# Expert weights loaded as eight neighbouring rows for each partition, with the normed rows written in that column order

## The chip, the cores and the metric

The kernel runs on one core of one Trainium2 chip. The metric is the device time of one execution in microseconds (us); the median of several runs counts, and a profiled execution gives the trace.

## What is computed

The reference is one layer of a hybrid model for two groups of tokens, 512 sample tokens and 128 prompt tokens of width 1024, all in float32. First comes a mixing part of three branches (retention, attention, a state space) whose sum goes through one output projection and is added to the input; it is not touched by the change. Then comes the part that matters here, a norm with scale and shift, a router, and a mixture of 16 experts with two experts for each token:

```python
x = x + gate1 * (merged @ p['w_out'])
h2 = _rms(x, p['norm2_g']) * (1.0 + scale2) + shift2
x = x + gate2 * _moe(h2, p['w_router'], p['b_router'], p['w_gate'], p['w_up'], p['w_down'])
...
logits = (h @ w_router).astype(jnp.float32) + b_router.astype(jnp.float32)
...
hid = jax.nn.silu(jnp.einsum('bld,edf->blef', h, w_gate)) * jnp.einsum('bld,edf->blef', h, w_up)
return jnp.einsum('blef,efd->bld', hid * combine[..., None], w_down)
```

The router's weights are 1024 x 16, and each expert has a gate and an up matrix of 1024 x 512 and a down matrix of 512 x 1024, 2 MB each. A sum over the 1024 columns of h may be taken in any order, so long as h and the rows of the weights agree in it.

## The kernel before, in words

Every engine has a program written out by hand, and the programs meet through semaphores. SP (SyncE) issues the loads of weights, POOL (GpSimd) the gathers and scatters, TensorE does the products, VectorE (DVE) and ScalarE (ACT) the rest. In the lists of DMA queues, q1 is SP's queue and q0 is POOL's.

**The norm and the router.** The 640 tokens are five tiles of 128 rows, t = 0 to 4, with a token on each partition. TensorE's order is the list `OUT_STEPS` (L557): the output product of a tile in two halves (`project_out`, L1048), the transposes of normed rows (`turn_rows`, L1056, by the helper at L649), and the router's product (`logits`, L1065). VectorE adds the residual (`residual`, L2214 and L2216), takes the root of the mean square (L2223 to L2228) and then writes the normed rows in `normed(t)`: one operation for x times root times scale (L2238) and one that adds the shift (L2239), over 1024 columns, in two halves for tile 4, so 12 operations in all, of which the eight of tiles 0 to 3 are over the full width. The result, NROWS, is what the transposes read, what `stored` writes to a scratch table (L2828), and what `spread` scatters to the experts' slots (L2836, an indirect DMA per tile and choice). The copies of transposed columns (`columns_in`, L2243) and the logits (L2247) follow on VectorE, and then the choice of group and expert (`choose_group`, from L2278) and the places in the slots. VectorE's order is written out: norm of tile 0, residual, norm of tile 1, ... and the last norm, that of tile 4, comes after the routing of the first tiles has begun.

**The experts.** Each expert has 128 slots in a scratch table. There are 13 tiles of 128 slots: single tiles hold one expert; of four experts three tiles are made otherwise, each with 96 rows of an expert of its own and 32 rows of a shared fourth. `MOE_STEPS` is TensorE's order: rows (transposes of a gathered tile, L1112), gate and up (L1129 for single tiles, L1133 for the others), turn (L1150), down (L1169 turns the last). ScalarE and VectorE make the hidden values (L1662, L1669, L2442), and ScalarE stores results (L1677). POOL loads the rows of tile t from the scratch table (L2863 and L2865), two tiles deep, after it has waited for all scatters (`pos_out`).

**The weights.** `WEIGHTS` lists 48 loads, j = 0 to 47, of 2 MB each: gate, up and down for a single tile; four gates, four ups and four downs for the others. They go in turn to a ring of seven homes (`RING`, L316). SP issues load j when the tile that used its home is done (`home_free`, L1321 to L1334); for j = 0 to 5 it waits for earlier stages to free the place, and for j = 6 until all scatters and stores of normed rows have landed (`pos_out`, `h2_out`) and the first tile of rows is free. A home is a tile of 128 partitions. A gate or up matrix comes in as `(k p) c -> p k c`: partition p has the rows p, 128 + p, 256 + p, ..., eight runs of 2 KB. A down matrix has four runs of 4 KB per partition. TensorE takes block k of the matrix with block k of the transposed rows (columns 128 k to 128 k + 127), k = 0 to 7.

The loops of `general_passes` (with `gate_up_in` and `down_in`) serve token counts that do not fit in the slots; they are not executed with these inputs.

Of the kernel before, what the change touches and what calls it, by code (L numbers as in the profile page):

```python
# [8 lines left out]
ALU = mybir.AluOpType  # L9
# [3 lines left out]
P = 128  # L13
D = 1024
KD = D // P
SAMPLE, PROMPT = 512, 128
T = SAMPLE + PROMPT
NT = T // P
# [28 lines left out]
def build(nc, a, STOP=99):  # L47
# [188 lines left out]
    X2 = Region(4 * T).take(NT, D)  # L236
    BCG1 = Region(4 * T + 5120).take(2, D)
    BCSH = Region(4 * T + 7680).take(2, D)
    BCSC = Region(4 * T + 10240).take(2, D)
# [27 lines left out]
    WR = r.take(KD, NE)  # L267
# [48 lines left out]
    RING = len(W_HOME)  # L316
    W_UP = [x.rearrange("p (k c) -> p k c", k=KD) for x in W_HOME]
    W_DOWN = [x.rearrange("p (k c) -> p k c", k=4) for x in W_HOME]
    WG, WU, WD = [W_UP[0], W_UP[3]], [W_UP[1], W_UP[4]], [W_DOWN[2], W_DOWN[5]]
# [66 lines left out]
    route_in, h2_ready, h2_out, zero_out = sem("router_inputs_in"), sem("normed_row_ready"), sem("normed_row_stored"), sem("slots_zeroed")  # L386
    routing, exp_ready, pos_out = sem("routing_stage"), sem("router_exponentials"), sem("rows_in_slots")

    slot_in = [sem(f"expert_weights_in{j}") for j in range(RING)]
# [24 lines left out]
    def engine_tools(eng, step):  # L414

        count = [0]

        def done(ins):
            count[0] += 1
            ins.then_inc(step, 1)
            eng.wait_ge(step, count[0])

        def going(ins):
            count[0] += 1
            ins.then_inc(step, 1)
        return done, going, lambda: count[0]
# [6 lines left out]
    def at_least(eng, s, n):  # L436

        if not isinstance(n, int) or n > 0:
            eng.wait_ge(s, n)
# [185 lines left out]
    def _(pe):  # L625
# [94 lines left out]
        def turn_x(t):  # L720
            pe.wait_ge(xn_ready, t + 1)
            for half in range(2):
                transposes(vec, [X[:, t, P * k:P * k + P] for k in range(4 * half, 4 * half + 4)])

        def begin(_):
            pe.wait_ge(rows_in, 80)
            out = vec.open(pe)
# [515 lines left out]
    def _(sp):  # L1243
# [28 lines left out]
        def load_su(half):  # L1272
            w, _, c0, cols = blocks[SU_BLOCK]
            sp.dma_start(W_SLOTS[slot_of[SU_BLOCK]][:, 4 * half:4 * half + 4, :],
                         w[512 * half:512 * half + 512, c0:c0 + cols].rearrange("(k p) c -> p k c", p=P)).then_inc(su_half_in[half], 16)
# [20 lines left out]
        for t in range(NT):  # L1296
            src = a["x_sample"][0, P * t:P * (t + 1), :] if t < NS else a["x_prompt"][0]
# [4 lines left out]
        while n_loaded[0] < FIRST_LAST_BLOCK:  # L1302
            load_block()
        sp.wait_ge(gates_used, 5)
        sp.dma_start(WR, a["w_router"].rearrange("(k p) e -> p k e", p=P)).then_inc(route_in, 16)
        sp.dma_start(BR, a["b_router"].rearrange("(o e) -> o e", o=1).broadcast_to([P, NE])).then_inc(route_in, 16)
        sp.dma_start(KM, a["k_moe"]).then_inc(route_in, 16)
        load_block()
# [4 lines left out]
        def load_weights(j, e):  # L1313

            which = WEIGHTS[j][0]
            home = (W_DOWN if which == "down" else W_UP)[j % RING]
            src = a[weight_name[which]][0]
            src = src[0] if e is None else src[bass.ds(e, 1)].rearrange("o r c -> (o r) c")
            sp.dma_start(home, src.rearrange("(k p) c -> p k c", p=P)).then_inc(slot_in[j % RING], 16)

        def home_free(j):  # L1321

# [14 lines left out]
        for j, (which, q, last_tile) in enumerate(WEIGHTS):  # L1337
            if q and q not in numbers:
                if not numbers:
                    sp.wait_ge(routing, ORDERED)  # L1340
                numbers[q] = sp.value_load(ORDER_E[0:1, q:q + 1], min_val=0, max_val=NE - 1)
            home_free(j)
            load_weights(j, numbers[q] if q else None)

        def gate_up_in(n, m, e, b):
            at_least(sp, up_full, n - 1)
            sp.dma_start(WG[b], a["w_gate"][0][e].rearrange("(k p) c -> p k c", p=P)).then_inc(slot_in[3 * b], 16)
            sp.dma_start(WU[b], a["w_up"][0][e].rearrange("(k p) c -> p k c", p=P)).then_inc(slot_in[3 * b + 1], 16)

        def down_in(n, m, e, b):  # L1350
            sp.wait_ge(dn1, NTILES + n - 1)
# [27 lines left out]
    def _(act):  # L1379
# [27 lines left out]
        def begin(_):  # L1407
            def squares(part):
                lo, hi = ROOT_PARTS[part]
                act.wait_ge(x_in[part], 16 * (hi - lo))  # L1410
                for t in range(lo, hi):
                    act_done(A(SQ, X[:, t, :], ACT.Square, accum_out=small[:, t:t + 1]))
                act.sem_inc(sq_ready, 1)

            def scaled(part):
                lo, hi = ROOT_PARTS[part]
                act.wait_ge(rms_ready, part + 1)
                for t in range(lo, hi):
                    A(X[:, t, :], X[:, t, :], ACT.Copy, scale=small[:, 16 + t:17 + t]).then_inc(xn_ready, 1)  # L1419

            squares(0)
            squares(1)
            scaled(0)
            act.wait_ge(free_d, 1)
            A(cT, BGC[:, 24:40].rearrange("p (s k) -> p k s", s=2), ACT.Tanh, scale=0.5).then_inc(tanh_c, 1)
            scaled(1)
            sca.k += 4
            modulate(0)
            params(0)
            modulate(1)  # L1430
            for t in range(NT):
                src = pro.take(act)
                pro.give(A(SU[:, t, :], src, ACT.Copy))
                act.wait_ge(free_p, pro.k)
                act.sem_inc(scr, 1)
# [298 lines left out]
    def _(dve):  # L1734
        vec = Bank(0, 4, full_d, free_d, LATE_ROWS)
        done, going, steps_so_far = engine_tools(dve, dve_step)
        V_ = nc.vector
        tt, ts, stt, cp = V_.tensor_tensor, V_.tensor_scalar, V_.scalar_tensor_tensor, V_.tensor_copy
# [123 lines left out]
        def params(hf):  # L1862
# [8 lines left out]
            eighth_turns()  # L1871

        def begin(_):
            cols = Bank(4, 2, full_a, free_a)

# [205 lines left out]
        for t in range(NT):  # L2081
            src = vec.take(dve)
# [12 lines left out]
        for d, t in KV_ORDER:  # L2095
            src = vec.take(dve)
# [10 lines left out]
        for t in range(NT):  # L2107
# [5 lines left out]
            src = vec.take(dve)  # L2113
# [17 lines left out]
        src = vec.take(dve)  # L2131
        vec.give(cp(KTT[:, 0:512], src))
        src = vec.take(dve)
# [4 lines left out]
        for i in range(4 * NT):  # L2138
            t, b = i // 4, i % 4
# [36 lines left out]
        for n in range(2):  # L2176
            ns = slice(512 * n, 512 * n + 512)
            for branch in range(3):
                for t in range(NT):
                    dst, tg = MER[:, t, ns], TG[3 * n + branch][:, t, :]  # L2180
                    src = vec.take(dve)
# [38 lines left out]
        def root(t, sums):  # L2220

            mean, half, y, u = (small[:, b + t:b + t + 1] for b in (8, 32, 16, 24))
            done(ts(mean, sums, 1.0 / D, EPS, ALU.mult, ALU.add))  # L2223
            done(ts(y.bitcast(I32), mean.bitcast(I32), -0.5, float(0x5f3759df), ALU.mult, ALU.add))
            done(ts(half, mean, -0.5, None, ALU.mult))
            for _ in range(3):
                done(ts(u, y, y, half, ALU.mult, ALU.mult))
                done(stt(y, u, 1.5, y, ALU.add, ALU.mult))  # L2228
            return y

        def normed(t):
            s, h = 0 if t < NS else 1, NROWS[:, t, :]
            dve.wait_ge(sq_ready, len(ROOT_PARTS) + t + 1)
            y = root(t, small[:, t:t + 1])
            if t == 0:
                dve.wait_ge(bc_in, 48)
            for cols in (slice(512, D), slice(0, 512)) if t == NT - 1 else (slice(0, D),):
                done(stt(h[:, cols], X2[:, t, cols], y, BCSC[:, s, cols], ALU.mult, ALU.mult))  # L2238
                tt(h[:, cols], h[:, cols], BCSH[:, s, cols], ALU.add).then_inc(h2_ready, 1)  # L2239

        def columns_in(t):
            src = vec.take(dve)
# [362 lines left out]
        mean, y, u = (small[:, b:b + NT] for b in (8, 16, 24))  # L2605
# [369 lines left out]
```

## Time and profile before

| what | value |
|---|---|
| median of 3 runs | 1283.51 us (1283.16 to 1284.45) |
| profiled execution, its own time | 1284.14 us |
| span of its trace | 1282.4 us |
| mean granted clock of TensorE | 0.972 of full speed |
| TensorE busy | 1195.0 us, 93% of the span, 5900 matmuls |
| VectorE busy | 546.9 us, 43% |
| ScalarE, GpSimd busy | 217.6 us, 219.2 us |
| DMA packets | 94158, 221.73 MB |
| SP's queue | 173.37 MB |
| HBM read | 190.19 MB |

The span is the time from the first to the last instruction in the trace; the execution's own time has some 2 us more around it. A row of instructions names the line of the kernel, the engine and the operation, what it writes and reads (REG is memory that the trace has no name for, banks is PSUM), and in brackets how long the engine was idle before it and what ended that. TensorE is busy in nearly the whole span, so the places where it is not are what a reader looks for. The norm and the router take the stretch from some 850 to 940 us, the experts that from 940 to some 1250, and the end is the combination of the experts' results and the last norm.

### The profile page before, as it was taken

The page shows a single profiled execution, that of the slowest core. Times are in us where ns is not written, and L with a number is a line of the kernel's source. Part 1 is how long each engine was busy: PE and PEld are TensorE (multiplying, and loading weights), DVE is VectorE, ACT ScalarE, POOL GpSimd, SP SyncE. Part 2 cuts the span into 40 slices and gives each one's busy share as a digit, 9 for nine tenths or more (in the row PEclk, how much of TensorE's full clock was granted, in tenths as well). Part 3 has the DMA queues.
Part 4 walks back from the last instruction along what each step waited for, and adds up shares of the span by engine and source line. Part 5 has one row for each costly group of instructions (what it writes and reads, how often), then busy time and mean ns, then how long its engine had stood idle before and what let it go on. Part 6 is the DMA issues. An engine that isn't in the chain of part 4 may idle for free. (4 is left out here: it accounts for less than half of the span.)

```text
span 1282.4 us, 15065 instructions
## 1 busy us (share of the span) xinstructions
PE 1195.0 (93%) x5900; PEld 584.1 (46%) x5900; DVE 546.9 (43%) x1255; ACT 217.6 (17%) x533; POOL 219.2 (17%) x329
## 2 busy tenths in 40 slices
PE   3989999999999999999999999999879989999993
PEld 2446554464856544544444444445643333333331
DVE  5585737839445413323212223344771321121246
ACT  3111021203353322222210100101100000000001
POOL 3029100010079430000000122420120000000030
PEclk9899998999999999999999999999889999999997
DMA  9432410140322090110212557661189999999982
GB/s 322 168 128 21 89 66 22 66 65 2 106 78 86 1 360 1 66 54 12 66 33 99 211 190 276 223 248 49 76 309 366 401 371 369 388 366 389 388 301 85
DMA packets 94158, 221.73 MB, mean 173 GB/s; under 512 B 7464, under 2 KB 9272, under 8 KB 93568
## 3 DMA queue, kind: packets, MB, share of 16 engines
q1 hardware_dynamic: 78000, 173.37, 37.7%
q0 software_dynamic: 14128, 41.01, 10.5%
q10 hardware_dynamic: 1952, 6.31, 1.2%
q8 instruction: 49, 0.80, 0.3%
q14 instruction: 29, 0.24, 0.1%
HBM read 190.19 MB, written 28.38 MB: 170 GB/s over the span
## 5 line engine op out<-in xcount | busy, mean ns | idle before, releaser
L886 PE MATMUL banks<-wring,HT 128*128 128x512 f32 x480 | 216.0, 597 | 0.0
L1133 PE MATMUL banks<-REG 128*32 128x512 f32 x1008 | 177.3, 596 | 1.8 <-DMA REG<-w_gate 1.8
L673 PE MATMUL banks<-wring,HT 128*128 128x512 f32 (+1 forms) x400 | 160.4, 561 | 0.5 <-ACT REG L1449 0.5
L1026 PE MATMUL banks<-wring,REG 128*128 128x512 f32 x320 | 139.4, 594 | 1.5 <-DVEq L433 1.5
L886 PEld LDWEIGHTS banks<-wring,HT 128*128 128x128 f32 x480 | 87.8, 191 | 95.4 <-issue 93.0
L673 PEld LDWEIGHTS banks<-wring,HT 128*128 128x128 f32 x400 | 76.7, 194 | 78.9 <-issue 75.8
L1026 PEld LDWEIGHTS banks<-wring,REG 128*128 128x128 f32 x320 | 60.1, 190 | 78.2 <-issue 76.2
L1133 PE MATMUL banks<-wring,REG 128*32 128x512 f32 x432 | 80.7, 622 | 3.6 <-DMA REG<-w_gate 3.6
L1133 PEld LDWEIGHTS banks<-REG 128*32 128x32 f32 x1008 | 47.3, 110 | 68.9 <-issue 66.9
L1048 PE MATMUL banks<-wring,REG 128*128 128x512 f32 x160 | 69.7, 593 | 0.0
L2145 DVE TENSOR_REDUCE REG<-banks 128x1 f32<-128x640 f32 (+1 forms) x40 | 26.8, 712 | 72.5 <-PE banks L967 72.5
L649 PE MATMUL banks<-ident,REG 128*128 128x128 f32 x250 | 37.9, 306 | 21.1 <-ACT REG L1419 7.7
L1133 PE MATMUL banks<-HT,REG 128*32 128x512 f32 x288 | 56.4, 593 | 0.0
L2151 DVE COPY REG<-banks 128x640 f32<-128x640 f32 (+1 forms) x40 | 26.9, 713 | 54.3 <-PE banks L977 54.3
L2442 DVE SCALAR_TENSOR_TENSOR REG<-HT,banks 128x512 f32<-128x512 f32 x13 | 8.9, 688 | 90.1 <-ACT HT L1662 89.9
L649 PEld LDWEIGHTS banks<-ident,REG 128*128 128x128 f32 x250 | 31.9, 157 | 33.1 <-ACT REG L1419 7.8
L1048 PEld LDWEIGHTS banks<-wring,REG 128*128 128x128 f32 x160 | 29.9, 190 | 35.4 <-issue 35.4
L1129 PE MATMUL banks<-REG 128*128 128x512 f32 x96 | 42.6, 596 | 1.4 <-ACT REG L1669 1.4
L1519 ACT ACTIVATE REG<-banks 128x512 f32<-128x512 f32 x30 | 17.8, 596 | 152.0 <-PE banks L886 152.0
L2469 DVE TENSOR_TENSOR REG<-banks,REG 128x512 f32<-128x512 f32 x24 | 16.6, 692 | 58.0 <-PE banks L1133 32.6
L752 PE MATMUL banks<-wring,HT 128*128 128x512 f32 x80 | 39.5, 652 | 1.4 <-DVE HT L1913 1.4
L1133 PEld LDWEIGHTS banks<-wring,REG 128*32 128x32 f32 x432 | 21.1, 114 | 38.0 <-issue 38.0
(406 smaller groups left out, 1512.4 us busy)
## 6 DMA issues: line engine op xcount, KB each, us to landing
wring<-w_in SPq DMA_DIRECT2D x11, 2048.0 KB, 7.7
REG<-w_down SPq DMA_DIRECT2D x10, 2048.0 KB, 18.1
REG<-w_gate SPq DMA_DIRECT2D x9, 2048.0 KB, 25.1
HT<-w_ada SPq DMA_DIRECT2D x8, 2048.0 KB, 8.1
REG<-w_up SPq DMA_DIRECT2D x8, 2048.0 KB, 20.0
wring<-w_up SPq DMA_DIRECT2D x7, 2048.0 KB, 16.0
scratch_x<-REG POOLq DMA_DIRECT2D x17, 512.0 KB, 10.4
wring<-w_gate SPq DMA_DIRECT2D x4, 2048.0 KB, 17.6
```

The costliest lines, as they stand in the source:

```text
L649: last = nc.tensor.transpose(out[:, P * j:P * j + P], src, ident[:])
L673: last = mm(out[:, 0:cols], HT[:, k, P * t:P * t + P], w[:, k, 0:cols], start=k == 0, stop=k == KD - 1)
L752: last = mm(outs[t], HT[:, k, P * t:P * t + P], w[:, k, :], start=k == 0, stop=k == KD - 1)
L886: last = mm(chan.bank(), HT[:, k, P * (i % NT):P * (i % NT) + P], gate[1][:, k, :], start=k == 0, stop=k == KD - 1)
L1026: last = mm(out, x[:, k, P * t:P * t + P], w[:, k, :], start=k == 0, stop=k == 3)
L1048: last = mm(out, MERT[:, k, P * t:P * t + P], out_w[n][1][:, k, :], start=k == 0, stop=k == KD - 1)
L1129: last = mm(out, columns(k), ws[0][:, k, cols], start=k == 0, stop=k == ks - 1)
L1133: last = mm(out[js, :], columns(k)[:, js], ws[j == 3][:, k, cols], start=k == 0, stop=k == ks - 1)
L1519: chan.give(A(TG[GATE_ORDER[i // NT]][:, i % NT, :], src, ACT.Tanh, scale=0.5))
L2145: V_.tensor_reduce(AMAX[:, half:half + 1], flat[:, 1024 * half:1024 * half + P * n], AX.X, ALU.max, negate=True).then_inc(s_max[half], 1)
L2151: cp(PT[half][:, 0:n, P * b:P * b + P], flat[:, 1024 * half:1024 * half + P * n].rearrange("p (c q) -> p c q", c=n)).then_inc(pt_ready[hal ...
L2469: done(tt(OUT[:, n % 2, ns], banks[:, 5 + half, :], GAIN[:, ns], ALU.mult))
```

## The change

The gate and up matrices are loaded as `(p k) c -> p (k c)`: partition p takes the rows 8 p to 8 p + 7, which lie next to one another in memory, in one run of 16 KB. The router's weights are taken in the same way, 512 B a partition. So that the products stay the same, block k of the normed rows has to hold the columns k, 8 + k, 16 + k, ...: `normed` writes NROWS in that order, 128 neighbouring elements for each k, and reads x, scale and shift in steps of eight elements (32 B). Down matrices, the transposes, the scatter and the row loads are as they were.

```diff
--- before.py
+++ after.py
@@ -1302,7 +1302,7 @@
         while n_loaded[0] < FIRST_LAST_BLOCK:
             load_block()
         sp.wait_ge(gates_used, 5)
-        sp.dma_start(WR, a["w_router"].rearrange("(k p) e -> p k e", p=P)).then_inc(route_in, 16)
+        sp.dma_start(WR, a["w_router"].rearrange("(p k) e -> p k e", p=P)).then_inc(route_in, 16)
         sp.dma_start(BR, a["b_router"].rearrange("(o e) -> o e", o=1).broadcast_to([P, NE])).then_inc(route_in, 16)
         sp.dma_start(KM, a["k_moe"]).then_inc(route_in, 16)
         load_block()
@@ -1316,7 +1316,10 @@
             home = (W_DOWN if which == "down" else W_UP)[j % RING]
             src = a[weight_name[which]][0]
             src = src[0] if e is None else src[bass.ds(e, 1)].rearrange("o r c -> (o r) c")
-            sp.dma_start(home, src.rearrange("(k p) c -> p k c", p=P)).then_inc(slot_in[j % RING], 16)
+            if which == "down":
+                sp.dma_start(home, src.rearrange("(k p) c -> p k c", p=P)).then_inc(slot_in[j % RING], 16)
+            else:
+                sp.dma_start(home.rearrange("p k c -> p (k c)"), src.rearrange("(p k) c -> p (k c)", p=P)).then_inc(slot_in[j % RING], 16)
 
         def home_free(j):
 
@@ -1344,8 +1347,8 @@
 
         def gate_up_in(n, m, e, b):
             at_least(sp, up_full, n - 1)
-            sp.dma_start(WG[b], a["w_gate"][0][e].rearrange("(k p) c -> p k c", p=P)).then_inc(slot_in[3 * b], 16)
-            sp.dma_start(WU[b], a["w_up"][0][e].rearrange("(k p) c -> p k c", p=P)).then_inc(slot_in[3 * b + 1], 16)
+            sp.dma_start(WG[b].rearrange("p k c -> p (k c)"), a["w_gate"][0][e].rearrange("(p k) c -> p (k c)", p=P)).then_inc(slot_in[3 * b], 16)
+            sp.dma_start(WU[b].rearrange("p k c -> p (k c)"), a["w_up"][0][e].rearrange("(p k) c -> p (k c)", p=P)).then_inc(slot_in[3 * b + 1], 16)
 
         def down_in(n, m, e, b):
             sp.wait_ge(dn1, NTILES + n - 1)
@@ -2228,15 +2231,19 @@
                 done(stt(y, u, 1.5, y, ALU.add, ALU.mult))
             return y
 
+        by_block = lambda v: v.rearrange("p (c k) -> p k c", k=KD)
+
         def normed(t):
             s, h = 0 if t < NS else 1, NROWS[:, t, :]
             dve.wait_ge(sq_ready, len(ROOT_PARTS) + t + 1)
             y = root(t, small[:, t:t + 1])
             if t == 0:
                 dve.wait_ge(bc_in, 48)
-            for cols in (slice(512, D), slice(0, 512)) if t == NT - 1 else (slice(0, D),):
-                done(stt(h[:, cols], X2[:, t, cols], y, BCSC[:, s, cols], ALU.mult, ALU.mult))
-                tt(h[:, cols], h[:, cols], BCSH[:, s, cols], ALU.add).then_inc(h2_ready, 1)
+            h = h.rearrange("p (k c) -> p k c", k=KD)
+            for ks in (slice(4, KD), slice(0, 4)) if t == NT - 1 else (slice(0, KD),):
+                x, scale, shift = (by_block(v)[:, ks, :] for v in (X2[:, t, :], BCSC[:, s, :], BCSH[:, s, :]))
+                done(stt(h[:, ks, :], x, y, scale, ALU.mult, ALU.mult))
+                tt(h[:, ks, :], h[:, ks, :], shift, ALU.add).then_inc(h2_ready, 1)
 
         def columns_in(t):
             src = vec.take(dve)
```

## Rows read from the trace of the kernel before

**Rows 1.** Stretches of the expert stage: busy time by engine, clock, DMA share, GB/s

```profile
core 0: us, PE busy (x) PEld busy (x) DVE busy (x) ACT busy (x) POOL busy (x), PEclk, DMA share, GB/s
1005.00:1010.00 5.00, 5.00 (x48) 1.61 (x44) 2.40 (x8) 0.60 (x1) 0.00 (x0) 1.00 1.03 410
1060.00:1065.00 5.00, 5.00 (x36) 1.33 (x31) 0.00 (x0) 0.00 (x0) 0.00 (x0) 0.64 1.04 389
1165.00:1170.00 5.00, 5.00 (x22) 2.51 (x24) 1.52 (x3) 0.00 (x0) 0.00 (x0) 1.00 1.05 387
```

**Rows 2.** Timeline of TensorE: start us, busy us, instruction, idle before and its releaser

```profile
945.11 7.03 PE L1129 MATMUL banks<-REG 128*128 128x512 f32 x16
957.34 1.97 PE L1112 MATMUL banks<-ident,REG 128*128 128x128 f32 x8 [5.19 <-DMA REG<-scratch_x]
960.30 1.97 PE L1112 MATMUL banks<-ident,REG 128*128 128x128 f32 x8 [0.99 <-DMA REG<-scratch_x]
...
1058.98 1.07 PE L1133 MATMUL banks<-wring,REG 128*32 128x512 f32 x3 [3.61 <-DMA REG<-w_gate]
...
1068.25 0.66 PE L1150 MATMUL banks<-ident,REG 128*128 128x128 f32 x4
...
1153.44 7.08 PE L1133 MATMUL banks<-REG 128*32 128x512 f32 x64 [1.76 <-DMA REG<-w_gate]
```

**Rows 3.** DMA queues, 792 to 793 us: packets, MB, share of 16 engines

```profile
q0 software_dynamic: 39, 0.32, 77.1%
q1 hardware_dynamic: 48, 0.10, 26.1%
```

**Rows 4.** DMA queues, 954 to 955 us

```profile
q0 software_dynamic: 47, 0.19, 67.5%
q1 hardware_dynamic: 48, 0.10, 37.4%
```

**Rows 5.** DMA issues, 938 to 950 us: engine, count, KB each, median us to landing

```profile
scratch_h<-REG POOLq DMA_DIRECT2D x1, 512.0 KB, 11.8
scratch_x<-REG,sel POOLq DMA_INDIRECT x1, 10.8
```

**Rows 6.** DMA queues, 946 to 948 us

```profile
q0 software_dynamic: 129, 0.48, 59.2%
q1 hardware_dynamic: 164, 0.34, 43.5%
```

**Rows 7.** Timeline of POOL

```profile
949.78 0.55 POOL L2863 DMA_DIRECT2D REG<-scratch_x  x1 [9.94 <-DMA scratch_x<-REG,sel]
```

**Rows 8.** Groups of VectorE, by form: busy us, mean ns, idle before

```profile
L2238 DVE SCALAR_TENSOR_TENSOR REG<-REG,small 128x1024 f32<-128x1024 f32 x4 | 5.1, 1284 | 0.1
L1756 DVE SCALAR_TENSOR_TENSOR REG<-REG 128x16 f32<-128x16 f32 x4 | 0.7, 176 | 0.1
L1925 DVE SCALAR_TENSOR_TENSOR REG<-REG 128x16 f32<-128x16 f32 x1 | 0.2, 167 | 0.0
L2278 DVE TENSOR_TENSOR REG<-REG 128x12 f32<-128x12 f32 x1 | 0.2, 180 | 1.6 <-ACT REG L1635 1.6
L2280 DVE TENSOR_TENSOR REG<-REG 128x12 f32<-128x12 f32 x1 | 0.2, 170 | 0.0
```

**Rows 9.** Timeline of VectorE in the norm and routing steps

```profile
872.68 0.69 DVE L2214 TENSOR_TENSOR REG<-banks,REG 128x512 f32<-128x512 f32 x1 [4.38 <-PE banks L1048]
...
881.41 0.69 DVE L2243 COPY REG<-banks 128x512 f32<-128x512 f32 x1
...
891.96 0.69 DVE L2214 TENSOR_TENSOR REG<-banks,REG 128x512 f32<-128x512 f32 x1 [6.18 <-PE banks L1048]
...
901.81 0.45 DVE L2278 TENSOR_TENSOR REG<-REG 128x12 f32<-128x12 f32 x4 [1.63 <-ACT REG L1635]
```

**Rows 10.** Timeline of TensorE in the same stretch

```profile
882.21 1.93 PE L1065 MATMUL banks<-REG 128*128 128x16 f32 x16
...
900.42 1.04 PE L649 MATMUL banks<-ident,REG 128*128 128x128 f32 x8
```

## The prediction, made before the change was run

> **What bounds the kernel now.** I read the expert stage first, because two of the three edits act there. In the table by stretch [rows 1] the reader sees both limits at once: between 1005 and 1010 us TensorE is busy for the whole 5 us while the 16 DMA engines are at a share of 1.03. So neither side has much room, and what counts is where TensorE stands still. The timeline of TensorE gives these places [rows 2]. (a) After the first expert's up product (starts 945.11, lasts 7.03) it waits 5.19 us for the gathered rows of tile 1 and 0.99 for those of tile 2. (b) At 1058.98 it has waited 3.61 us for a gate matrix, and comes back at a granted clock of 0.64 [rows 1], half speed: the 64 matmuls of that gate take until 1068.25, 9.27 us, where the same work at 1153.44 takes 7.08. (c) At 1153.44 it has waited 1.76 us for a gate matrix. No other wait for weights appears in the stage, which has 13 tiles. Before the experts, from some 870 us on, VectorE's routing work and TensorE hand over to each other; the five norm steps lie in that chain.
>
> So the change can win at most (b) and (c) by quicker weights; it can lose in the norm steps, and at (a), whose wait is a POOL transfer and not a weight.
>
> **Part 1, gate and up in runs of 16 KB instead of 2 KB (32 loads).** The rate: in a stretch of gate and up loads the engines move 387 GB/s, in one of down loads, whose runs are 4 KB, 410 [rows 1]. Longer runs: beside one another at 792 us, 39 packets of 8 KB hold 77.1% of 16 engine-microseconds, 316 ns each, and 48 of 2 KB hold 26.1%, 87 ns [rows 3]. That is 229 ns for 6 KB more, so I estimate 16 KB at 316 + 8/6 x 229 = 621 ns, or 16 x 16,384 B in 621 ns = 422 GB/s, 9% over 387. Between 945 and 1045 us the DMA engines are saturated and two thirds of the bytes are gate and up: 100 us x 35 B/ns x 2/3 = 2.3 MB more, at 0.387 MB/us some 6 us of lead, more than the 3.61 of (b). From 1112 to 1153 it is 2.5 us, more than the 1.76 of (c). Both waits go, and with (b) its slow gate: 3.61 + (9.27 - 7.08) + 1.76 = **7.6 us gained**. Behind them the next thing is TensorE's own order without gaps; a faster load beyond that gains nothing, and SP's shorter issue times gain nothing, since nothing but loads is queued behind them.
>
> The Trainium skill, DMA: Bandwidth & Descriptors, section Specifications, says that transfers of 512 B and more already run at line rate. By that rule 2 KB runs lose nothing and the 7.6 us would be 0. The trace does not agree: 387 against 410 GB/s [rows 1].
>
> **Part 2, what the long runs do to other queues.** At 792 us the two queues (q0 is POOL's, q1 SP's) take turns one packet each, 39 to 48, although one packet is four times the other [rows 3]; at 954 us it is 47 to 48 with 4 KB against 2 KB [rows 4]. A POOL packet then waits for one packet of SP's queue. If a run of 16 KB stays one packet, that wait grows from 87 to 621 ns, by 534 ns. Where does someone wait for POOL? At (a). The last scatter of normed rows landed only 10.8 us after its issue, the store behind it 11.8 [rows 5], because gate matrices j = 3 to 5 came in beside them (129 against 164 packets at 946 us [rows 6]). POOL waited 9.94 us for the scatter and then issued the row loads of tiles 1 and 2 [rows 7]. The scatter has 128 rows, 8 packets an engine and one that signals: 9 x 0.534 = 4.8 us later, and TensorE with it. The row loads of the two tiles are 20 packets an engine: at most 20 x 0.534 = 10.7 us more. But j = 3 to 5 are only 24 packets an engine, of which the scatter and the store use up some 18 in turn, and j = 6 is issued only when both have landed (`home_free`), so most row packets find SP's queue empty or starting. I take 2 of the 10.7. **(a) costs 7 us**, between 0 (runs cut up) and 15. Later row loads are issued at least one tile before use, and SP's stores of results have two buffers; I cost these at nothing, covered by a gate or up product of 7.1 us each; without that cover it is some 4 us for a row load.
>
> **Part 3, the norm steps with strided reads.** Each of the twelve operations, eight of them over 1024 columns (1.28 us for the first kind [rows 8]), now reads two operands, or one, in steps of 8 elements, 32 B. No long strided operation is in the trace. The nearest: 12 elements in steps of 16 B from both operands take 180 ns, 12 neighbouring ones 170 [rows 8], 0.83 ns for each element. Against it: 16 elements in steps of 32 B from one operand take 167, neighbouring ones 176, but that instruction began under the end of another. So 0 to 0.83 ns by rows, and I take 0.83, since it has the same operation kind and stood alone: 1024 x 0.83 = 0.85 us an operation, 1.7 us a tile (the halves of tile 4 add up to the same).
>
> The Trainium skill, Advanced Engine Details and Errata, section SBUF Cachelines, says that SBUF is read in lines of 16 bytes and that another line for each access brings a penalty, which it does not size. Of the rows above one agrees (180 against 170) and one does not (167 against 176). With one VectorE cycle of 1.04 ns for each element, an estimate from that page and the rows, the term below would be 5.5.
>
> What of it reaches the end [rows 9, 10]: tiles 0 and 1 make VectorE 3.4 us late, and it stands idle 4.38 us before 872.68: hidden by TensorE's output product. Tile 2 has no cover: the copy at 881.41 feeds TensorE's logits at 882.21, so both engines are 1.7 late. The 6.18 us idle before 891.96 is no cover either, as it ends with a product that is now 1.7 late. Tile 3 adds 1.7; the transposes at 900.42 and ScalarE's exponentials wait for it, and of the 1.63 us that VectorE idles before 901.81 I let 0.9 absorb. Tile 4 adds 1.7 with nothing beside it. 1.7 + 1.7 - 0.9 + 1.7 = **4.2 us lost**, between 0 (free strides) and 5.1 (nothing absorbed).
>
> **Part 4.** The router's weights come in 128 runs of 512 B instead of 1024 of 64 B: the same 64 KB in fewer, longer runs, so I cost it at nothing, and a gain is hidden too, as the load is issued ahead of weight matrices of the output product, which is read first. The `general_passes` loads are not executed.
>
> **The sum** against the profiled execution's own 1284.14 us: 4.2 + 7 - 7.6 = +3.6, 1287.7. The median of the runs is 0.6 lower, so I forecast **1287.1 us**. About 0.2% (2.6 us) is what a measurement can tell from no change.
>
> **Rivals.** (R1) The 16 KB runs do not hold the queue: they are cut into pieces of the old order, still a quicker stream, and POOL's turns stay short. Then (a) costs nothing: 4.2 - 7.6 = -3.4, 1280.1; with free strides 1275.9. For it: no run of SP's queue above 4 KB is in the trace, so that one is kept whole is not shown; against it: POOL's 8 KB packets are whole. This is the case that ends faster; it decides if (a) stays under 5.2 + 0.99 + 1 us. The Trainium skill, DMA: Bandwidth & Descriptors, section SWDGE vs HWDGE vs iDMA, speaks of packets of preferably 4096 B at most, which would be this case; the 8 KB packets disagree. (R2) Strided reads cost nothing, POOL starves: 7 - 7.6 = -0.6, 1282.9. For it the 167 ns; against it the 180. (R3) The loads are no faster, since SBUF writes or HBM limit them and not the packets: +4.2 + 7 = +11.2, 1294.7. For it: TensorE reads all the while; against it: 410 against 387.
>
> **How the numbers follow.** Forecast 0.45, R1 0.27, R2 0.18, R3 0.10. Low end: R1 with free strides, 1276; high end: the forecast with (a) at 13 and strides at 5.1, 13 + 5.1 - 7.6 = +10.5, 1294, which takes in most of R3. The forecast alone has 1283 to 1294. Faster by over 0.2%: R1 nearly whole, 0.25, and the low end of R2, 0.04: 0.29. Within: 0.16 of the forecast, 0.12 of R2, 0.02 of R1: 0.30. Slower: 0.41.
>
> **What would show it.** Right: the norm lines at about 2.1 us instead of 1.28; SP's queue with 128 packets a gate load; the wait for tile 1's or 2's rows near 957 longer by 5 to 10 us; no wait for a gate matrix at the places of (b) and (c), and no granted clock under 1 there. Wrong: norm lines unchanged; packets of 2 or 4 KB still; or (b) still there.

## The result, and the profile after

The changed kernel takes 1291.43 us (median of 4 runs, 1290.88 to 1292.23) against 1283.34 us of the kernel before (4 runs, 1282.66 to 1284.45): a ratio of 1.0068, 95% interval 1.0055 to 1.0080. It is 8.1 us slower, where 3.6 were forecast. The profiled execution has a span of 1290.2 us against 1282.4, so the trace has 7.8 us to account for, and the sum of the prediction, +3.6, lacks more than half of it.

The page of the changed kernel first. Busy times are nearly what they were (TensorE 1195.0 before); the packets have become fewer, 94158 before, with the same bytes:

```profile
PE 1196.4 (93%) x5900; PEld 584.6 (45%) x5900; DVE 555.3 (43%) x1255; ACT 217.8 (17%) x533; POOL 220.9 (17%) x329
...
DMA packets 64590, 221.73 MB, mean 172 GB/s; under 512 B 6440, under 2 KB 8376, under 8 KB 59904
...
q1 hardware_dynamic: 48432, 173.37, 36.5%
```

So the time went into gaps. To see which, I cut the span at three instructions that both kernels have. These are, in the timelines of the kernel before, the first residual of the norm part (VectorE), the gate product of the first expert, and the first gate product of a tile of three experts (both TensorE):

```profile
837.47 0.69 DVE L2214 TENSOR_TENSOR REG<-banks,REG 128x512 f32<-128x512 f32 x1 [6.59 <-PE banks L1048]
...
938.17 7.10 PE L1129 MATMUL banks<-HT,REG 128*128 128x512 f32 x16 [2.10 <-DVE REG L2435]
...
962.20 8.24 PE L1133 MATMUL banks<-wring,REG 128*32 128x512 f32 x64
```

and in those of the changed kernel:

```profile
836.63 0.69 DVE L2217 TENSOR_TENSOR REG<-banks,REG 128x512 f32<-128x512 f32 x1 [6.43 <-PE banks L1048]
...
943.54 7.11 PE L1129 MATMUL banks<-HT,REG 128*128 128x512 f32 x16 [2.09 <-DVE REG L2442]
...
976.98 8.59 PE L1133 MATMUL banks<-wring,REG 128*32 128x512 f32 x60
```

The differences of these times give three stages. The same cut, made in the trace of every experiment below, gives this table (us; worked out from the start times; the first column is the time up to the first cut, which no edit touches and which shows how much two executions differ by themselves):

| kernel | to the first residual | norm and routing | first expert, then rows of tiles 1 and 2 | from there to the end | span |
|---|---|---|---|---|---|
| before | 837.5 | 100.7 | 24.0 | 320.2 | 1282.4 |
| changed | 836.6 | 106.9 | 33.4 | 313.2 | 1290.2 |
| long runs alone | 835.6 | 101.0 | 32.8 | 313.3 | 1282.8 |
| strides alone | 837.2 | 108.6 | 24.1 | 320.1 | 1290.0 |
| changed, j = 3 to 5 in 2 KB | 837.4 | 106.7 | 23.8 | 312.8 | 1280.7 |
| changed, all in 4 KB pieces | 835.7 | 108.3 | 25.1 | 312.7 | 1281.8 |
| two rows a partition | 838.4 | 101.1 | 24.9 | 312.9 | 1277.3 |
| four rows a partition | 837.0 | 108.2 | 28.6 | 313.0 | 1286.8 |
| stride on TensorE | 836.0 | 107.8 | 29.6 | 312.4 | 1285.7 |
| the same, j = 3 to 5 in 2 KB | 837.5 | 107.8 | 23.7 | 313.5 | 1282.5 |
| two rows, j = 3 to 5 in 2 KB | 835.7 | 101.1 | 23.8 | 313.5 | 1274.1 |
| two rows, j = 5 held back | 837.3 | 101.5 | 25.3 | 312.1 | 1276.2 |

The change costs 6.2 us in the norm and routing, 9.4 in the wait for rows, and gains 7.0 behind it; with the 0.8 us by which this execution came earlier to the first cut that is the 7.8.

**The gain.** In the groups of TensorE from 850 us on, the products of the tiles of three have no idle time before them; before, 1.76 and 3.61 us of waits for gate matrices stood there [rows 2]. The other group is the transposes of gathered rows, whose wait has grown from 6.2 us (5.19 + 0.99 [rows 2]) to 15.6:

```profile
L1133 PE MATMUL banks<-REG 128*32 128x512 f32 x1008 | 175.0, 593 | 0.0
L1133 PE MATMUL banks<-wring,REG 128*32 128x512 f32 x432 | 79.2, 613 | 0.0
...
L1112 PE MATMUL banks<-ident,REG 128*128 128x128 f32 x96 | 14.5, 300 | 15.6 <-DMA REG<-scratch_x 15.6
```

**The wait for rows.** These are TensorE's two waits, and POOL's issues in front of them (timelines of the changed kernel, which answer to [rows 2, 7]):

```profile
968.22 1.97 PE L1112 MATMUL banks<-ident,REG 128*128 128x128 f32 x8 [10.71 <-DMA REG<-scratch_x]
975.08 1.97 PE L1112 MATMUL banks<-ident,REG 128*128 128x128 f32 x8 [4.89 <-DMA REG<-scratch_x]
...
944.63 0.58 POOL L2835 DMA_DIRECT2D scratch_h<-REG  x1
957.08 0.55 POOL L2870 DMA_DIRECT2D REG<-scratch_x  x1 [11.86 <-DMA scratch_x<-REG,sel]
```

From POOL's store to the first row load it is 12.45 us; before it was 949.78 [rows 7] less 939.26, the start of that store, 10.52: the scatter is 1.9 us later. From the first row load to the transposes it is 11.14 us, before 957.34 - 949.78 = 7.56: 3.6 later. The second wait is 3.9 longer (4.89 against 0.99). Together 9.4. What happens in the queues is seen from 950 to 951 us and, while the row loads are under way, from 958 to 961 (changed kernel; packets, MB, share of 16 engines):

```profile
q1 hardware_dynamic: 18, 0.29, 72.3%
q0 software_dynamic: 18, 0.07, 17.9%
...
q1 hardware_dynamic: 77, 1.00, 77.9%
q0 software_dynamic: 77, 0.32, 25.5%
```

The reader is to see the equal counts. SP and POOL still take turns packet by packet, though a packet of SP's now holds an engine for 72.3% x 16 us / 18 = 643 ns, against 87 ns of a 2 KB packet [rows 3]. (Of the 77 packets of SP's queue some are the short ones that signal the end of a load: 1.00 MB is 61 runs of 16 KB.)

Two more windows show where the second wait comes from. The three matrices j = 3 to 5 are 6.3 MB, and that is what SP's queue moves between 945.9 and 966 us. The store of normed rows lands only 18.0 us after its issue (11.8 before [rows 5]), so SP issues j = 6 late, at 962.83, and its packets begin after 967. The first pair of lines is from 964 to 967 us, the second from 970 to 973 (changed kernel):

```profile
q0 software_dynamic: 176, 0.59, 80.4%
q1 hardware_dynamic: 21, 0.08, 9.0%
...
q1 hardware_dynamic: 67, 1.10, 96.0%
q0 software_dynamic: 14, 0.04, 3.1%
```

In the first POOL has the engines nearly to itself and the rows come in quickly. In the second the last rows of tile 2 come in a few at a time, between the long packets of j = 6, and TensorE waits for them until 975.08.

**The norm.** The operations of 1024 elements have become longer by 0.80 us each (1284 ns before [rows 8]; the add took 1225):

```profile
L2245 DVE SCALAR_TENSOR_TENSOR REG<-REG,small 128x1024 f32<-128x1024 f32 x4 | 8.3, 2085 | 0.1
L2246 DVE TENSOR_TENSOR REG<-REG 128x1024 f32<-128x1024 f32 x4 | 8.1, 2016 | 0.1
```

TensorE now pauses before the logits of tile 0 (882.95), and what follows is slower. First its timeline, then the same place in the timeline of the kernel before, then the changed kernel's table by stretch of 2 us (columns as in [rows 1]):

```profile
882.95 1.93 PE L1065 MATMUL banks<-REG 128*128 128x16 f32 x16 [1.67 <-issue]
...
885.89 8.47 PE L1048 MATMUL banks<-wring,REG 128*128 128x512 f32 x16
894.20 1.85 PE L1065 MATMUL banks<-REG 128*128 128x16 f32 x16
```

```profile
884.89 7.03 PE L1048 MATMUL banks<-wring,REG 128*128 128x512 f32 x16
891.76 1.85 PE L1065 MATMUL banks<-REG 128*128 128x16 f32 x16
```

```profile
884.00:886.00 2.00, 2.00 (x17) 2.00 (x17) 0.46 (x2) 0.60 (x1) 0.00 (x0) 0.84 0.32 125
886.00:888.00 2.00, 2.00 (x4) 0.89 (x4) 0.69 (x1) 0.00 (x0) 0.00 (x0) 0.50 0.00 0
888.00:890.00 2.00, 2.00 (x5) 0.81 (x4) 0.00 (x0) 0.00 (x0) 0.00 (x0) 0.80 0.00 0
890.00:892.00 2.00, 2.00 (x6) 0.86 (x5) 0.00 (x0) 0.00 (x0) 0.00 (x0) 1.00 0.00 0
```

The output product behind the pause takes 8.47 us, and its twin in the kernel before 7.03 us (from 884.89, at a granted clock of 1.00 all along). The granted clock is at 0.50 from 886 to 888, which is 1.2 GHz, and comes back to 2.4 GHz by 890. The pause of 1.67 us costs 1.44 us more behind it. The prediction had the pause and not this.

### The profile page after: what moved, and what is told of

Same layout as the page of the kernel before. It is cut to its first block and busy times, and to the rows that moved or that the text cites. A ratio compares the mean times of both kernels' runs of the same rounds, so it can differ in the third digit from the quotient of the medians.

```text
span 1290.2 us, 15065 instructions
## 1 busy us (share of the span) xinstructions
PE 1196.4 (93%) x5900; PEld 584.6 (45%) x5900; DVE 555.3 (43%) x1255; ACT 217.8 (17%) x533; POOL 220.9 (17%) x329
## 6 DMA issues: line engine op xcount, KB each, us to landing
wring<-w_gate SPq DMA_DIRECT2D x4, 2048.0 KB, 11.8
```

## The experiments

Each is compared with runs of the kernel before on the same chip: the first four with 1283.17 us (21 runs), the next four with 1282.92 (18 runs), the last two with 1283.07 (7 runs). The theory is the three terms of the table; the experiments take them apart.

### Long runs alone

The norm and the router's load are put back; only the gate and up matrices come in 16 KB runs.

```diff
-            h = h.rearrange("p (k c) -> p k c", k=KD)
-            for ks in (slice(4, KD), slice(0, 4)) if t == NT - 1 else (slice(0, KD),):
...
+            for cols in (slice(512, D), slice(0, 512)) if t == NT - 1 else (slice(0, D),):
+                done(stt(h[:, cols], X2[:, t, cols], y, BCSC[:, s, cols], ALU.mult, ALU.mult))
+                tt(h[:, cols], h[:, cols], BCSH[:, s, cols], ALU.add).then_inc(h2_ready, 1)
```

> Gate and up matrices in 16 KB runs; norm and router as in the kernel before, so that rows of the weights and columns of the normed rows do not match and the experts' products are other numbers (routing and all shapes are the same). Theory (three terms: strides +6, longer wait for the scatter and the gathered rows +9.4, no wait for gate matrices -7.0): norm operations at 1.28 us again, the first expert starts where it did before, the wait for the rows of tiles 1 and 2 stays near 15.6 us in all, no wait for a gate matrix: before + 2.4, about 1285.8. Rival (the wait for the rows is long because the late norm shifts POOL against SP): the wait falls back to some 6 us and the time to before - 7, about 1276.

Measured: 1286.0 us (10 runs), ratio 1.0025 (1.0015 to 1.0034), 2.8 us over the kernel before. The norm operations are at 1283 ns again, and no wait for a gate matrix is left. The wait for rows stayed, as TensorE's timeline of this kernel shows:

```profile
961.08 1.97 PE L1112 MATMUL banks<-ident,REG 128*128 128x128 f32 x8 [10.45 <-DMA REG<-scratch_x]
967.56 1.97 PE L1112 MATMUL banks<-ident,REG 128*128 128x128 f32 x8 [4.52 <-DMA REG<-scratch_x]
```

The norm is on time here and the second stage still takes 32.8 us, against 33.4 in the changed kernel. So the late norm has next to no part in that wait, and the rival falls. By themselves the long runs lose: 8.8 us in the second stage, 6.9 gained behind it.

### Strides alone

The kernel before with the strided norm and the router's weights in the new layout; gate and up matrices as before.

```diff
-        sp.dma_start(WR, a["w_router"].rearrange("(k p) e -> p k e", p=P)).then_inc(route_in, 16)
+        sp.dma_start(WR, a["w_router"].rearrange("(p k) e -> p k e", p=P)).then_inc(route_in, 16)
...
+                x, scale, shift = (by_block(v)[:, ks, :] for v in (X2[:, t, :], BCSC[:, s, :], BCSH[:, s, :]))
+                done(stt(h[:, ks, :], x, y, scale, ALU.mult, ALU.mult))
```

> Norm with strided reads and router weights in the new layout; gate and up matrices loaded in 2 KB runs as before, so the experts' products are other numbers (routing is the same). Theory: norm operations near 2.08 and 2.02 us, the first expert starts some 6 us later, the waits for rows (6.2 us) and gate matrices (3.6 and 1.8) stay: before + 5.5 to 6.5, about 1289.3. Rival (part of the delay is given back, since the expert weights already loaded get a lead): the waits for gate matrices go, before + 1, about 1284.

Measured: 1289.94 us (4 runs), ratio 1.0056 (1.0040 to 1.0073), 6.8 us over the kernel before. Norm and routing take 108.6 us instead of 100.7, and nothing is given back in the last stage (320.1 us, 320.2 before): the wait of place (b) is still there in TensorE's timeline, and the pause before the logits of tile 0 as well:

```profile
883.52 2.91 PE L1065 MATMUL banks<-REG 128*128 128x16 f32 x16 [1.66 <-issue]
...
1066.57 1.07 PE L1133 MATMUL banks<-wring,REG 128*32 128x512 f32 x3 [3.15 <-DMA REG<-w_gate]
```

The two halves add up to 9.6 us, and the whole change to 8.1; the intervals are wide enough for that. In the profiled executions norm and routing took 108.6 us here and 106.9 in the changed kernel, and the experiment with pieces of 4 KB shows where the 1.7 us lie.

### The changed kernel with j = 3 to 5 in pieces of 2 KB

The three gate matrices that come in beside the scatter are each fetched by two DMAs, of every other row, so that their packets are short. (TensorE's waits for these matrices count both DMAs; the other matrices still come in 16 KB runs.)

```diff
+            elif in_pieces(j):
+                for b in range(2):
+                    sp.dma_start(home.rearrange("p (a b s) c -> p a b (s c)", a=4, b=2)[:, :, b, :],
+                                 src.rearrange("(p a b s) c -> p a b (s c)", p=P, a=4, b=2)[:, :, b, :]).then_inc(slot_in[j % RING], 16)
```

> The changed kernel, but gate matrices j = 3 to 5 come in pieces of 2 KB (two DMAs each, every other row). Theory (queues take turns packet by packet, and a packet of 16 KB holds the queue for some 640 ns): the last scatter lands as soon as before, POOL's wait falls from 11.9 to about 10 us, the wait for the rows of tile 1 falls from 10.7 to about 6; that for tile 2 falls less, since j = 6 still comes in long runs beside it. In all 15.6 becomes 7 to 11, time 1284 to 1287.5. Rival (the rows are late because the weights take the bandwidth, whatever the packet): wait and time as in the changed kernel, 1291.

Measured: 1282.57 us (10 runs), ratio 0.9997 (0.9983 to 1.0010), 8.9 us under the changed kernel's median, more than expected, and no different from the kernel before. The theory holds, and the rival falls: the same bytes come beside the scatter. POOL waits 8.55 us for it instead of 11.86, and of the two waits for rows only the first is left. The second tile's rows come in time, and its transposes wait for VectorE:

```profile
954.32 0.55 POOL L2876 DMA_DIRECT2D REG<-scratch_x  x1 [8.55 <-DMA scratch_x<-REG,sel]
...
962.04 1.97 PE L1114 MATMUL banks<-ident,REG 128*128 128x128 f32 x8 [3.97 <-DMA REG<-scratch_x]
966.01 1.94 PE L1114 MATMUL banks<-ident,REG 128*128 128x128 f32 x8 [2.01 <-DVE REG L2448]
```

I had expected j = 6, still in long runs, to keep the second wait alive. It did not, because it no longer met the rows: the transposes of both tiles had begun by 966.01, and from 967 to 970 us SP's queue still moved packets of 2 KB (472 packets, 0.93 MB). So it is enough to shorten three matrices of 48 to take away the whole 9.4 us. That j = 6 in long runs would do no harm beside the rows is not shown; in the changed kernel the last rows of tile 2 came in beside it.

### The changed kernel with all gate and up matrices in pieces of 4 KB

```diff
+    in_pieces = lambda j: WEIGHTS[j][0] != "down"
...
+                    sp.dma_start(home.rearrange("p (a b s) c -> p a b (s c)", a=2, b=2)[:, :, b, :],
+                                 src.rearrange("(p a b s) c -> p a b (s c)", p=P, a=2, b=2)[:, :, b, :]).then_inc(slot_in[j % RING], 16)
```

> The changed kernel, but all gate and up matrices come in pieces of 4 KB (two DMAs each). Theory: a packet of 4 KB holds the queue for about 160 ns instead of 640, so the wait for rows falls to about 7.5 us in all; down matrices in 4 KB pieces move 410 GB/s, which is enough to keep the waits for gate matrices away: strides +6, rows +1.3, waits -7, about 1283.5. Rival (only runs of 16 KB are quick enough): the waits of 3.6 and 1.8 us come back, about 1290.

Measured: 1285.9 us (6 runs), ratio 1.0034 (1.0021 to 1.0046); its profiled execution took 1283.61. The stages came out as expected: the wait for rows is 5.49 + 1.77 = 7.3 us, and no wait for a gate matrix comes back (313 us in the last stage). The median is 2.4 us over the expected one, and no trace explains it, since the profiled execution was the fastest of the six. In that one norm and routing took 108.3 us, 1.4 more than in the changed kernel, with the same instructions and the same pause of TensorE. What differs is how long the clock stays low behind it: the granted clock is 0.50 from 884 to 890 us, where in the changed kernel it was 0.50 from 886 to 888 only (timeline of TensorE):

```profile
882.00 2.44 PE L1067 MATMUL banks<-REG 128*128 128x16 f32 x16 [1.66 <-issue]
...
886.02 9.05 PE L1050 MATMUL banks<-wring,REG 128*128 128x512 f32 x16
894.90 1.85 PE L1067 MATMUL banks<-REG 128*128 128x16 f32 x16
...
963.48 1.97 PE L1114 MATMUL banks<-ident,REG 128*128 128x128 f32 x8 [5.49 <-DMA REG<-scratch_x]
967.22 1.97 PE L1114 MATMUL banks<-ident,REG 128*128 128x128 f32 x8 [1.77 <-DMA REG<-scratch_x]
```

From the logits of tile 0 to those of tile 1 it is 12.90 us here (882.00 to 894.90). In the kernel before it was 9.55 (882.21 [rows 10] to 891.76), in the changed one 11.25 (882.95 to 894.20). Over all kernels there are three values. It is 9.6 without the pause (before, two rows); with it 11.2 (changed, and with j = 3 to 5 in 2 KB) or 12.9 (this one, strides alone, four rows). The pause and the slower clock behind it thus add 1.7 or 3.4 us to this stretch. Each value is from one profiled execution, so that a kernel has its value in every execution is not shown.

So 4 KB are long enough for the gain. The Trainium skill, DMA: Bandwidth & Descriptors, section Specifications, has transfers of 512 B already at line rate; the runs do not agree, since the waits of 3.61 and 1.76 us that 2 KB runs leave [rows 2] are gone with 4 KB.

### Two, and four, neighbouring rows for each partition

If 4 KB do, a partition need take only two neighbouring rows. Then the norm reads in steps of two elements, 8 B. `RUN` is 2 here, and 4 in the second kernel (8 KB, steps of 16 B); the products take the block of columns that belongs to a block of rows (`of_row`).

```diff
+    RUN = 2
+    of_row = [(k % RUN) * (KD // RUN) + k // RUN for k in range(KD)]
...
+                sp.dma_start(home.rearrange("p (a s) c -> p a (s c)", s=RUN), src.rearrange("(a p s) c -> p a (s c)", p=P, s=RUN)).then_inc(slot_in[j % RING], 16)
...
+        by_run = lambda v: v.rearrange("p (m r) -> p r m", r=RUN)
```

> Two neighbouring rows for each partition instead of eight: runs of 4 KB, and the norm reads in steps of two elements (8 B); blocks of the weights are paired with the blocks of columns that belong to them. What is measured is the price of a stride and of a run. If the stride costs by how far apart the elements lie, and two neighbours still come together: norm operations at 1.28 and 1.22 us again, wait for rows about 7.3 us in all as with 4 KB pieces, no wait for gate matrices: before - 7 + 1.1, about 1277.5. Rival (every step other than one element costs the same 0.8 ns): norm operations 2.08 and 2.01 us, +6, about 1283.5.

Measured: 1277.86 us (6 runs), ratio 0.9960 (0.9947 to 0.9972), as expected and 5.1 us under the kernel before. The step of 8 B costs nothing. VectorE's group and TensorE's two waits:

```profile
L2247 DVE SCALAR_TENSOR_TENSOR REG<-REG,small 128x1024 f32<-128x1024 f32 x4 | 5.1, 1284 | 0.1
...
958.81 1.97 PE L1114 MATMUL banks<-ident,REG 128*128 128x128 f32 x8 [5.30 <-DMA REG<-scratch_x]
962.55 1.97 PE L1114 MATMUL banks<-ident,REG 128*128 128x128 f32 x8 [1.77 <-DMA REG<-scratch_x]
```

Without the pause the clock stays up too: the output product behind the logits of tile 0 takes 7.03 us, and norm and routing 101.1.

> The same with four neighbouring rows: runs of 8 KB, steps of 16 B. Turn-taking: a packet of 8 KB holds the queue for some 316 ns, between 87 (2 KB) and 643 (16 KB), so the wait for the rows is 6.2 + 9.4 x 229 / 556, about 10 us in all. Stride: at full price (2.08 us) +6 + 3.9 - 7, about 1286; free, about 1280. Rival for the rows: whatever is longer than 4 KB costs the full 15.6 us.

Measured: 1288.55 us (6 runs), ratio 1.0044 (1.0031 to 1.0057), 2.5 us over what the theory gave with the full price. The step of 16 B costs as much as that of 32 B, and the wait for rows is 7.04 + 3.72 = 10.8 us, where 10 were expected from the time of a packet:

```profile
L2247 DVE SCALAR_TENSOR_TENSOR REG<-REG,small 128x1024 f32<-128x1024 f32 x4 | 8.3, 2075 | 0.1
...
966.20 1.97 PE L1114 MATMUL banks<-ident,REG 128*128 128x128 f32 x8 [7.04 <-DMA REG<-scratch_x]
971.89 1.97 PE L1114 MATMUL banks<-ident,REG 128*128 128x128 f32 x8 [3.72 <-DMA REG<-scratch_x]
```

With runs of 2, 4, 8 and 16 KB the second stage is 24.0, 24.9, 28.6 and 33.4 us: it grows with the packet, so the rival of a threshold at 4 KB falls.

### The stride on TensorE instead

The norm writes as before, and TensorE reads every eighth column in the transposes and where it picks the first expert's rows.

```diff
+        by_eight = lambda v, k: v.rearrange("p (c k) -> p k c", k=KD)[:, k, :]
...
-                last = nc.tensor.transpose(banks[:, k // 4, P * (k % 4):P * (k % 4) + P], ROWS2[:, t % 2, P * k:P * k + P], ident[:])
+                last = nc.tensor.transpose(banks[:, k // 4, P * (k % 4):P * (k % 4) + P], by_eight(ROWS2[:, t % 2, :], k), ident[:])
```

> Runs of 16 KB as in the changed kernel, but the normed rows are written as before; TensorE reads every eighth column in the transposes and in the picking of the first expert's rows; the second half of tile 4's transposes no longer starts ahead of the first. If strided reads are free on TensorE: strides +1.4 (tile 4 alone), rows +9.4, waits -7.0, about 1287. Rival (TensorE pays as VectorE does, some 0.1 us for each of 216 blocks): about 1297 to 1307.

Measured: 1288.73 us (5 runs), ratio 1.0045 (1.0027 to 1.0064), between the two. The stride is not free on TensorE. The groups of weight loads take 336 ns where the rows are picked (228 in the kernel before) and 196 in the transposes of gathered rows (154 before); the first 48 picks, from 921.30, take 11.68 us instead of 7.67, and the other 32 take 7.92 instead of 3.84:

```profile
L1090 PEld LDWEIGHTS banks<-REG 128*128 128x128 f32 x80 | 19.3, 336 | 1.2 <-DVEq L2328 1.2
L1114 PEld LDWEIGHTS banks<-ident,REG 128*128 128x128 f32 x96 | 13.3, 196 | 18.9 <-DMA REG<-scratch_x 13.0 <-issue 5.9
...
921.30 11.68 PE L1090 MATMUL banks<-REG 128*128 128x128 f32 x48
```

Norm and routing thus take 107.8 us, no less than with the stride on VectorE. Only the second stage is shorter (29.6 us, 33.4 in the changed kernel). POOL's scatters do not wait for the picks: its store behind them starts at 941.87, 1.9 us before the first expert (943.73); in the changed kernel it starts 1.1 us after it. The expected price of 0.1 us fits the picks. The expected times of 1297 and more were not reached: the transposes pay only 0.04 us each.

> The same with gate matrices j = 3 to 5 in pieces of 2 KB. If both causes are removed, what is left is the gain alone: +1.4 + 0 - 7, about 1278; if TensorE pays for the stride, 9 us under the kernel with the stride on TensorE alone.

Measured: 1282.9 us (10 runs), ratio 0.9993 (0.9981 to 1.0005), 5.8 us under the kernel just told of, not 9. The second stage falls to 23.7 us, about what it is in every kernel with 2 KB packets there (23.7 to 24.1); there were only 5.9 to win.

### Two rows a partition: short pieces, or one load held back

What is left of the wait for rows was attacked in two ways, both on top of the kernel with two rows.

```diff
+    in_pieces = lambda j: 3 <= j <= 5
...
+                    sp.dma_start(home.rearrange("p (a s) c -> p a s c", s=RUN)[:, :, b, :],
+                                 src.rearrange("(a p s) c -> p a s c", p=P, s=RUN)[:, :, b, :]).then_inc(slot_in[j % RING], 16)
```

> Two neighbouring rows for each partition (runs of 4 KB, steps of 8 B), and the gate matrices j = 3 to 5 in pieces of 2 KB, two DMAs each. Theory (turns of packets): POOL's wait for the last scatter falls from 9.7 to some 8.5 us as it did with long runs, the wait for rows from 7.1 to about 6 us in all: about 1276.7, 1 us under the kernel with two rows alone. Rival (two DMAs a matrix cost SP as much as the turns give): no change, 1277.9.

Measured: 1277.11 us (4 runs), ratio 0.9953 (0.9936 to 0.9969), as expected. POOL waits 8.91 us for the last scatter instead of 9.67, and the second stage is 23.8 us. By time alone this kernel cannot be told from the one with two rows; both beat the kernel before and the changed one.

```profile
946.93 0.55 POOL L2878 DMA_DIRECT2D REG<-scratch_x  x1 [8.91 <-DMA scratch_x<-REG,sel]
```

```diff
-                         [released[FIRST_LAST_BLOCK]], [released[FIRST_LAST_BLOCK + 1]], [released[FIRST_LAST_BLOCK + 1]],
+                         [released[FIRST_LAST_BLOCK]], [released[FIRST_LAST_BLOCK + 1]],
+                         [released[FIRST_LAST_BLOCK + 1], (pos_out, 16 * 2 * NT)],
```

> Two neighbouring rows for each partition, and the load j = 5 waits until the scatters have landed, so that only two matrices instead of three come in beside them. Theory: the scatter lands 2 to 3 us earlier, the wait for rows falls from 7.1 to about 4 us; the matrix j = 5 is needed only by tile 2's gate, some 25 us after the scatter: about 1275. Rival (the held matrix is late, or takes the turns from the row loads behind the scatter): the wait for rows stays at 7 us, or a wait for a gate matrix appears behind it: 1278 to 1282.

Measured: 1278.23 us (4 runs), ratio 0.9955 (0.9939 to 0.9972): no gain, and the theory's 1275 was missed. POOL's wait is 9.36 us, hardly shorter:

```profile
949.82 0.55 POOL L2873 DMA_DIRECT2D REG<-scratch_x  x1 [9.36 <-DMA scratch_x<-REG,sel]
```

The rival's words fit: the wait for rows is 4.19 + 2.13 = 6.3 us, but the first expert's gate product in front of it runs at a lower clock (granted 0.50 from 940 to 942 us; 8.80 us instead of 7.11), and the second stage is no shorter (25.3 us, 24.9 with two rows alone). The traces show that there was nothing to take away. When POOL's wait ended, SP's queue had moved 2.06 MB here (941.2 to 949.8 us) and 2.10 MB with two rows alone (941.5 to 950.4), in both cases about one matrix. If the queue serves its loads in order, which these sums suggest and no run tests, the third stood behind the first two and took no turns from the scatter. How many loads were queued then mattered less than how long a packet was.

## Why the prediction was right or wrong

The sign, the likeliest case and the range (1276 to 1294) held; the size did not: +8.1 us against +3.6. By its steps:

- **Part 1, the quicker loads, 7.6 us gained: right.** Both waits went, as did the slow gate behind (b): 7.0 us. Long runs alone showed 6.9 by themselves. The estimate of a 16 KB packet, 621 ns, measured 643. What the part overlooked is that 4 KB give the whole gain.
- **Part 2, the turns of packets, 7 us lost: mechanism right, size 9.4.** The step that failed was "I take 2 of the 10.7" for the row loads. I argued that the scatter and the store use up the long packets of j = 3 to 5 before the row loads come. They do not: when the first row load was issued (957.08), 3.9 MB of the 6.3 had moved, and the rest took turns with the rows until 966. Nor was j = 6 too late to matter, since the last rows of tile 2 came in beside it. The row loads lost 3.6 + 3.9 = 7.5 us. The scatter, for which I had 4.8, lost 1.9. The two errors had opposite signs, so that 7 came as near to 9.4 as it did is luck. That the loss goes when these three matrices alone are in short pieces was shown; the share of j = 6 in the second wait is read from the queues, and no run has it alone in short pieces.
- **Part 3, the strides, 4.2 us lost: the price was right, a term was missing.** An operation takes 0.80 us more (0.85 predicted). Along TensorE's timeline the delays that I listed are there: 1.6 us at the logits of tile 0, 0.65 for tile 3, 1.6 for tile 4, in all 3.9. Norm and routing lost 6.2 us. The other 2.4 are a lower clock behind the pauses: 1.7 us around the output product after 884, and 0.7 in the picking of rows, whose first 48 take 8.34 us instead of 7.67. I had priced exactly this for (b), with its half-speed gate [rows 1], and not for the pauses that my own sum created.
- **Part 4, the router's load: nothing seen**, as forecast.
- **The rivals.** R1 (runs cut up) fell by the packets of 643 ns; R2 (free strides) by 2085 ns; R3 (no faster loads) by the waits that are gone. The rule of the Trainium skill, Advanced Engine Details and Errata, section SBUF Cachelines, which I weighed in part 3, wants two hits on a line of 16 bytes. It agrees with all three strides: 1284 ns at 8 B, with two elements to a line, 2075 at 16 B and 2085 at 32 B, with one.

The difference of the sums: 2.0 (norm) + 2.4 (rows) + 0.6 (gain) is 5.0; less 0.8, by which the profiled execution came earlier to the norm, it is the 4.2 us that the trace has more than the sum.

What stays open: why the last scatter lost only 1.9 us, what decides between the short and the long stretch of low clock behind the same pause, and where the 2.4 us lie by which the median with 4 KB pieces is over the expected one. No run took a pause of TensorE away and left all else; that the pauses lower the clock is read from the rows.

## What to carry to other kernels

Make a run only as long as the waits need: here 4 KB removed every wait that 16 KB removed, let a layout of two rows do, whose step of 8 B VectorE reads for nothing, and won 5.1 us where eight rows lost 8.1. Before lengthening a stream's packets, look for who shares the DMA engines with it, and price a turn as the time of one packet, for every packet still waiting. And where a sum creates a new pause on TensorE, add the slower clock behind it.

## What the runs showed that I had not expected

- The same pause of 1.65 us on TensorE was followed by 1.7 us of lost time in the profiled executions of two kernels and by 3.4 in those of three, as the granted clock came back sooner or later.
- Among the three steps tried a strided read on VectorE has two prices: none at 8 B, 0.8 ns an element at 16 and at 32 B.
- TensorE's weight loads pay for a step of 32 B as well: 42 ns more in the transposes of gathered rows (154 to 196), 108 where rows are picked (228 to 336).
- Of the 32 loads in long runs only those beside the chain of scatter and row loads did harm, j = 3 to 5 and, behind them, j = 6. Where there is no such chain long runs cost nothing that the last stage shows: it takes 313.2 us with 16 KB and 312.7 with 4 KB.
